# Requests for the second tile of x held behind pieces of the first, and attention masks applied straight from PSUM

### What is the reference?

```python
x = x + 0.5 * swiglu(rmsnorm(x, g1), w_gate, w_up, w_down)          # D_FF 2816
proj = rmsnorm(x, gm) @ w_in + b_in                                   # q, k, v, gated part
y_attn = sliding_window_sink_attention(q, k, v, sinks)               # 8 heads of 64, window 128
y_gmlp = chunked_spatial_gating(gelu(zg), ...)                        # chunks of 128
x = x + concat(rmsnorm(y_attn), rmsnorm(y_gmlp)) @ w_out + b_out
x = x + 0.5 * swiglu(rmsnorm(x, g2), w_gate2, w_up2, w_down2)
return rmsnorm(x, g_final)
# attention of a block of 128 queries: scores against the block before and its own block;
# p = softmax with a sink; p is masked (causal in its own block, anticausal in the one before)
```

### What does the change do?

The requests for the first two pieces of a1 are issued once the third piece of a0 has landed, and those for its last two once the fourth has. ScalarE's copy of the turned weights is removed: VectorE multiplies both masks straight from the PSUM bank, which is free again when the second product is done and no longer when the copy is. VectorE now waits for TensorE's turn and for the matmuls with the values of the block before.

```diff
@@ program_sp
         for i in range(4):
             rows("a0", i, *TILE["a0"])
         for i in range(4):
+            if i % 2 == 0:
+                sp.wait_ge(x_in[f"a0_{2 + i // 2}"], 16)
             rows("a1", i, *TILE["a1"])
@@ program_pe, turned
             m.then_inc(p_t, 1)
-            free[b] = (a_pt, n + 1)
+            free[b] = (d_mk, 2 * n + 2)
@@ program_act
-        def turned(step):
-            n = step[1]
-            act.wait_ge(p_t, n + 1)
-            if n:
-                act.wait_ge(p_pv, n)
-            act.h.activation(pc_sb[:, 1, :, :].rearrange("p h q -> p (h q)"), BANK["t", n].bitcast(BF16),
-                             AF.Copy).then_inc(a_pt, 1)
@@ program_dve
         def masked(step):
             n = step[1]
-            dve.wait_ge(a_pt, n + 1)
+            dve.wait_ge(p_t, n + 1)
+            if n:
+                dve.wait_ge(p_pv, n)
+            pt = BANK["t", n].bitcast(BF16).rearrange("p (h q) -> p h q", h=8)
             for kb in range(2):
-                dve.h.tensor_tensor(pc_sb[:, kb, :, :], pc_sb[:, 1, :, :],
-                                    tri_sb[:, 1 - kb, :].unsqueeze(1).to_broadcast([128, 8, 128]),
+                dve.h.tensor_tensor(pc_sb[:, kb, :, :], pt, tri_sb[:, 1 - kb, :].unsqueeze(1).to_broadcast([128, 8, 128]),
                                     ALU.mult).then_inc(d_mk, 1)
```

More of the change, by code:

```diff
@@ L294, in build_program @@
     a_q, a_z, a_u, a_lv = [semaphore(n) for n in ("a_q", "a_z", "a_u", "a_lv")]
-    a_lrs, a_ex, a_pt, a_y = [semaphore(n) for n in ("a_lrs", "a_ex", "a_pt", "a_y")]
+    a_lrs, a_ex, a_y = [semaphore(n) for n in ("a_lrs", "a_ex", "a_y")]
     d_con, d_bp, d_ap, d_a, d_dn = [semaphore(n) for n in ("d_con", "d_bp", "d_ap", "d_a", "d_dn")]
@@ L950, in weighted @@
                              AF.Copy).then_inc(a_y, 1)
-        do = {"sq": sq, "rs": rs, "up": up, "k": k, "q": q, "z": z, "u": u, "ln": ln, "X": exps, "T": turned,
-              "PV": weighted}
+        do = {"sq": sq, "rs": rs, "up": up, "k": k, "q": q, "z": z, "u": u, "ln": ln, "X": exps, "PV": weighted}
         act.h.dma_start(out=cvec_sb[:, :], in_=cvec_d).then_inc(c_cvec, 16)
```

### Where does the old version spend its time?

One profiled execution on the slowest core, in us unless ns is written; L12 is line 12 of the kernel. 1 busy time (PEld: TensorE's weight loads), 2 busy tenths in 40 slices (PEclk: granted clock), 3 DMA queues, 4 the chain that ended last, 5 costly groups with the idle time before them and its releaser, 6 DMA issues.

```text
span 1206.8 us, 17812 instructions; the slowest of 8 cores (1205.2 to 1206.8 us)
## 1 busy us (share of the span) xinstructions
PE 1184.2 (98%) x6457; PEld 588.4 (49%) x6457; DVE 533.2 (44%) x911; ACT 427.6 (35%) x569; POOL 189.2 (16%) x216
## 2 busy tenths in 40 slices
PE   6999999999999999999999999999999999999997
PEld 4566666655444444444444444444444444444444
DVE  3422332244447753365643377632757412332235
ACT  3311011224365432557233655324573222103114
POOL 0010000000102421034300014311143000000000
PEclk8999999999999999999999999999999999999999
DMA  8599333432543439544445443376334244744643
GB/s 177 104 174 193 71 55 69 84 66 53 93 76 67 73 53 142 102 71 79 77 82 87 73 84 64 70 119 110 69 68 81 46 84 86 125 78 89 115 78 140
DMA packets 36644, 109.46 MB, mean 91 GB/s; under 512 B 4048, under 2 KB 10704, under 8 KB 36560
## 3 DMA queue, kind: packets, MB, share of 16 engines
q0 software_dynamic: 23504, 90.55, 44.7%
q1 hardware_dynamic: 12912, 17.74, 5.0%
q10 hardware_dynamic: 144, 0.03, 0.0%
HBM read 190.45 MB, written 8.39 MB: 165 GB/s over the span
## 4 chain that ended last, share of the span: by engine, by line
PE 91%; DVE 3%; DMA 2%; ACT 2%; issue 1%; POOL 0%; SPq 0%; DVEq 0%; ACTq 0%; POOLq 0%
PE psf L610 25%; PE psf L614 25%; PE psf L634 23%; PE psm L817 4%; PE psm L728 2%; PE psm L751 2%; PE psm L662 2%; PE psm L740 2%; DVE pc_sb L1089 1%; DMA x_sb<-xT 1%; DMA wf_sb<-wdn 1%; PE ps_s L765 1%; PE psm L780 1%; PE psm L792 1%; PE psm L713 1%
## 5 line engine op out<-in xcount | busy, mean ns | idle before, releaser
L610 PE MATMUL psf<-h_sb,wf_sb 128*128 128x512 bf16 (+1 forms) x1464 | 324.3, 364 | 0.0
L614 PE MATMUL psf<-h_sb,wf_sb 128*128 128x512 bf16 (+1 forms) x1464 | 324.1, 364 | 0.0
L634 PE MATMUL psf<-a_sb,wf_sb 128*128 128x512 bf16 (+2 forms) x1606 | 313.5, 353 | 0.4 <-DMA wf_sb<-wdn 0.4
L1003 DVE TENSOR_TENSOR a_sb<-silu_sb,psf 128x512 bf16<-128x512 bf16 (+1 forms) x198 | 127.2, 642 | 411.4 <-PE psf L614 314.3
L886 ACT ACTIVATE silu_sb<-psf 128x512 bf16<-128x512 f32 (+1 forms) x198 | 111.0, 561 | 339.5 <-PE psf L610 332.1
L634 PEld LDWEIGHTS psf<-a_sb,wf_sb 128*128 128x128 bf16 x1606 | 153.5, 98 | 148.3 <-issue 1.7
L614 PEld LDWEIGHTS psf<-h_sb,wf_sb 128*128 128x128 bf16 x1464 | 143.3, 98 | 150.9
L610 PEld LDWEIGHTS psf<-h_sb,wf_sb 128*128 128x128 bf16 x1464 | 140.3, 98 | 143.7 <-issue 3.0
L1012 DVE SCALAR_TENSOR_TENSOR x_sb<-psf,x_sb 128x512 f32<-128x512 f32 (+2 forms) x152 | 91.1, 604 | 157.5 <-PE psf L634 157.1
L505 POOL DMA_DIRECT2D wf_sb<-wup x84 | 45.2, 539 | 513.5 <-PE psf L614 315.6
L861 ACT ACTIVATE sq_sb<-x_sb 128x2048 bf16<-128x2048 f32 x26 | 49.5, 1905 | 143.4 <-PE psm L662 104.3
(11 more groups left out here) (100 smaller groups left out, 816.4 us busy)
## 6 DMA issues: line engine op xcount, KB each, us to landing
wf_sb<-wup POOLq DMA_DIRECT2D x84, 512.0 KB, 6.3
wf_sb<-wdn POOLq DMA_DIRECT2D x31, 704.0 KB, 7.6
wm_sb<-win POOLq DMA_DIRECT2D x24, 512.0 KB, 7.7
wm_sb<-wout POOLq DMA_DIRECT2D x16, 512.0 KB, 6.3
outT<-x_sb SPq DMA_DIRECT2D x24, 256.0 KB, 3.3
x_sb<-xT SPq DMA_DIRECT2D x2, 2048.0 KB, 23.2
x_sb<-xT SPq DMA_DIRECT2D x8, 384.0 KB, 12.2
wm_sb<-wup POOLq DMA_DIRECT2D x4, 512.0 KB, 7.8
```

The costliest lines, as they stand in the source:

```text
L610: m = pe.h.matmul(pg[:, 0:n], w[:, 0, d, :], h_sb[:, d, c0:c0 + n], start=d == 0, stop=d == 7)
L614: m = pe.h.matmul(pu[:, 0:n], w[:, 1, d, :], h_sb[:, d, c0:c0 + n], start=d == 0, stop=d == 7)
L634: m = pe.h.matmul(po[:, 0:n], w[:, l, k * 128:(k + 1) * 128], a_sb[:, l, c0:c0 + n], start=l == 0, stop=l == 10)
L1003: dve.h.tensor_tensor(a_sb[:, lf % 11, c0:c0 + n], silu_sb[:, g % 2, 0:n], BANK["up", g][:, 0:n], ALU.mult).then_inc(d_a, 1)
```

### What were the times without the change?

| what | value |
|---|---|
| median of 3 runs | 1208.75 us (1208.51 to 1208.76) |
| profiled execution: its time, its span | 1208.38 us, 1206.8 us |
| TensorE (PE) busy | 1184.2 us, 98% |
| VectorE (DVE), ScalarE (ACT), GpSimd (POOL) busy | 533.2, 427.6, 189.2 us |
| granted TensorE clock, mean; from 14 to 20 us | 0.995; 0.50 |
| DMA in the six windows of 2 us from 2 to 14 us | 220, 227, 187, 198, 157, 261 GB/s (2.50 MB) |
| bytes of tile a0, and of one weight unit | 4 x 384 KB, 512 KB |
| line 1003, DVE, bf16 x f32 from PSUM, 128x512, x198 | 642 ns mean |

### What did the forecast say?

TensorE, busy 1184.2 of 1206.8 us, was taken to bound the kernel, so only its waits could be won back. Opening 1.7 plus masks 1.9 minus 0.2 gave 3.4 us: 1205.3 us, range 1202.8 to 1208.3.

### What happened to the run time?

New time over old: 0.9985, so close to no change.

The change takes the kernel from 1208.70 to 1206.91 us (medians of repeated runs): a ratio of 0.9985, 95% interval 0.9979 to 0.9992, which is 1.8 us (1.0 to 2.5). The forecast was 3.4 us.

The account below looks back on a forecast made before the run.

Parts of the forecast that it names:

- The masks' term: Attention masks read from PSUM: nearly all of TensorE's 1.9 us wait for masks comes back, less 0.2 us.
- The few tenths: Mask step: waits lost because the PSUM bank stays taken longer, 0.2 us taken off in the sum.
- The duration of a mask: DVE masks reading PSUM: estimated by line 1003 (512 columns in 0.64 us) at 1.2 to 1.3 us each, never stretched.
- The opening's term: Kernel start: holding a1's requests lets the first real product start near 19.0 us instead of 20.72 us, 1.7 us gained.
- a0 and the first weight unit alone ... at the same 208 GB/s done near 12.1 us: Opening: without a1 queued behind, these 2.10 MB would land near 12.1 us, where a0's fourth piece landed near 14.3 us.
- a0's end comes about 2 us earlier: Opening: tile a0 would finish landing about 2 us sooner once a1's requests are held; not all of that kept.
- Time won early: Whole kernel: whatever TensorE wins early, it keeps to the end.
- the 19.0 us forecast: Opening: start of TensorE's first real product, two squares and four statistics after a1's second piece landed near 17.3 us.

### Why was the prediction right in its direction and wrong on where the gain comes from?

**The main cause: masks that no longer stretch.** The kernel got 1.8 us faster (1208.70 to 1206.91 us), and the masks bring all of it: with the new masks alone and the requests for x as before, it took 1206.82 us against 1209.35 us, 2.5 us less. VectorE multiplied SBUF by SBUF before. Where GpSimd worked beside it (12 masks of 32), one such mask took 1.56 to 2.86 us in place of 0.68 us, and four times per kernel TensorE stood and waited for the second of a pair. A mask that reads its weights from PSUM takes 0.68 us, every one of 32, though 12 of them still overlap a product of GpSimd. The two attention stretches of the kernel shrank from 148.7 and 147.9 to 147.4 and 146.2 us, 3.0 us in sum, on every core alike. That it is the place of the operand was shown by keeping ScalarE's copy, and the wait for it, and only letting the masks read PSUM: 2.6 of the 3.0 us came. The Trainium skill ("VectorE: DVE Perf Modes", section "Two Vector instructions with no wait between them") says that an instruction with two SBUF tensor inputs reads the second one through an interface that it shares with GpSimd. The traces agree: beside GpSimd a mask took up to 2.86 us with both inputs in SBUF, and 0.68 us with one in PSUM.

**The masks' term was sized at 1.7 us and came to 3.0 us.** The prediction took TensorE's listed wait for masks, 1.9 us, as all there was to win, less 0.2 us. The wait did go in full. Left out was what hangs on it. In each of the four blocks in which TensorE waited, its products of the masked weights with the values had run as two pairs of 0.41 us with the wait between them, and now run in one piece of 0.62 us; that is 0.2 us a block, and four times that is about the 0.73 us by which TensorE's busy time fell in the two stretches. The rest is the missing copy: TensorE's wait for the weights that GpSimd divides by their sum falls from 1.0 to 0.7 us, and it doesn't fall where the copy is kept (1.1 us). Idle time and busy time together, 2.27 and 0.73 us, are the 3.0 us. The few tenths that the prediction took off for the bank that stays taken longer stand in no row of waits.

**The duration of a mask was guessed wrong, without harm.** The prediction put a mask from PSUM at 1.2 to 1.3 us, from a product of bf16 with f32 in PSUM. It took 0.68 us, as long as from SBUF without GpSimd beside it: the weights in the bank are bf16, and the f32 instruction was the wrong one to compare with.

**The opening's term was wrong: forecast 1.7 us gained, measured none.** The step that failed is "a0 and the first weight unit alone ... at the same 208 GB/s done near 12.1 us", and with it "a0's end comes about 2 us earlier". The last piece of a0 was squared near 14.2 us in the mean of the eight cores before and near 13.9 us after. Holding back all of a1 left it at 13.7 to 14.3 us, 0.6 us sooner in the mean than with the same masks and no hold (14.4 to 14.9 us): the stretch to 14 us then moved 2.13 MB at 152 GB/s in place of 2.50 MB at 179 GB/s. Holding back the first weight unit and nothing of a1 brought it to 11.1 to 11.7 us on every core. So a0 was held up mainly by the weight unit beside it, and a1's pieces queued behind it took 0.6 us and not 2. The GB/s were a sum over both queues and not a pool from which a0 gets what a1 leaves. The Trainium skill has the rule ("DMA: Bandwidth & Descriptors", section "Queues, rings and completion order"): each DMA engine takes its queues' rings in turn, a packet at a time. That fits the larger part of what these runs show: a1 stands in a0's own queue, the weight unit in another. What took the 0.6 us stays open.

**Time won early was not kept.** The prediction also said that TensorE keeps to the end what it wins early. On the slowest core of the changed kernel its first real product did start at 19.37 us where it had been 20.72, near the 19.0 us forecast. But a0's last piece came only 0.1 us sooner there; the granted clock from 18 to 20 us was 0.99 where it was 0.50, and 18 filler products took 3.37 us in place of 4.05. TensorE then waited 2.28 us for the second weight unit. On every core, before and after, it waits 1.5 us or more behind the first product, for that unit or for VectorE; on the core where the first product came earliest of all, at 18.32 us, it waited longest, 3.5 us.

**The sum came near in part by luck.** Of the 3.4 us forecast 1.7 came from the opening, which brought nothing, and 1.7 from the masks, which brought 3.0 us; the two errors went opposite ways.

**What the held requests did do.** With them alone the kernel took 1209.88 us against 1209.35 us, ratio 1.0004 (0.9994 to 1.0014). a1's fourth piece landed later, so the third weight unit was requested at 20.4 us in the mean of eight cores where it was 19.4 us. The second unit was requested 0.6 us sooner (16.9 and 17.5 us), but the unit that waits for its landing was requested 0.4 us later (24.7 and 24.3 us): the second unit was under way about 1 us longer. That a1's late half, now beside it, is the reason wasn't tried. Cores differ: six reached tile a2 at 54.2 to 55.3 us, two at 56.5 and 57.1 us, and those two were the slowest of all, 1205.1 and 1204.9 us, where the others took 1202.1 to 1203.6 us. Before, the latest core was there at 55.8 us. The metric is the slowest core, so this may be how some of the mixer's 3.0 us was given back; the interval around the held requests' ratio doesn't show it.

On both late cores TensorE's clock adds to it. Windows of the changed kernel, on the later-ending of the two (stretch, us, busy us of PE, PEld, DVE, ACT, POOL, granted clock, DMA share, GB/s):

```profile
22.00:24.00 2.00, 0.78 (x5) 0.26 (x3) 0.00 (x0) 1.03 (x2) 0.00 (x0) 1.00 0.82 129
24.00:26.00 2.00, 0.94 (x4) 0.47 (x5) 1.82 (x4) 1.85 (x3) 0.53 (x1) 0.72 1.08 182
26.00:28.00 2.00, 2.00 (x8) 0.99 (x7) 2.00 (x5) 0.13 (x1) 0.00 (x0) 0.50 0.71 76
28.00:30.00 2.00, 2.00 (x13) 1.16 (x12) 1.47 (x3) 0.37 (x1) 0.00 (x0) 0.93 0.90 166
```

TensorE waits 2.28 us for the second weight unit, and behind the wait the granted clock is 0.50 (1.2 in place of 2.4 GHz): the next eight products take 2.72 us, where eight of the same form take 1.46 us later on. On the other late core the wait is 3.52 us, and from 26 to 30 us the granted clock is 0.62 and 0.52. The 16 products behind this wait take 4.3 us on these two cores and 2.8 us on the other six, and on all eight before. With the held requests alone they took 4.4 us on one core, again the latest at tile a2 (57.1 us); with the new masks alone, and with the masks from PSUM and the copy kept, they took 2.8 us on all eight.

**A little more went at the end.** In the kernels without the copy, ScalarE starts one square of the last stage 0.3 us later, with no wait of its own to show for it, and TensorE waits 0.7 us for it where it waited 0.4 us; with the copy kept it is 0.4 us. It makes the 3.0 us about 2.7 us; with the start of a2 0.2 us later in the mean, that leaves about 2.5 us, where the mean span of the cores fell by 2.4 us. Why it starts later wasn't tried.

### What carries over to other kernels?

The listed wait of the engine that bounds the kernel need not be all that its removal brings: look at what the late operand cuts in two. Nor is time that it wins early kept by itself: look at what it waits for next. Where an instruction has a median of 0.68 us and a maximum of 2.86 us, look which engine works beside the long ones, and try another place for an operand before removing work. Before requests are held back to speed up a transfer, find out which other transfer slows it: hold each suspect back once and read when the transfer lands.

### What did the runs show of the hardware that was not expected?

- A VectorE product of 1024 columns of bf16 from PSUM with bf16 from SBUF took 681 ns, against 684 ns with both in SBUF.
- With both inputs in SBUF and a product of GpSimd beside it, the same VectorE product took 1.56 to 2.86 us; with one input in PSUM it took 0.68 us.
- GpSimd was slowed by the overlap as well: its product that writes qu_sb took 2.62 us beside the stretched masks and takes 2.35 us since.
- Taking 4 transfers of 384 KB out of the queue behind a transfer brought it forward by 0.6 us in the mean (14.4 to 14.9 us, then 13.7 to 14.3 us); taking one unit of 512 KB out of the other queue did so by about 3 us (11.1 to 11.7 us).
- Behind TensorE's wait for a weight unit the granted clock fell to 0.50 on some cores: the next 16 products took 4.3 to 4.4 us on three cores with the held requests, and 2.8 us on all others.
